# A MoE trunk kernel: expert outputs added to the residual stream in memory by a scatter

## The diff under test

The weight of every slot is computed once per layer, by 16 small matmuls of the slot map with the weights split into three bf16 parts, and applied as the scale of the copy of a block's output. The stream is stored to memory (`h_d`) tile by tile beside the router. Each block's scaled output is then added to `h_d` by one indirect DMA with an add, on GpSimd's queue; each scatter waits until the one before has landed. Padding slots point to spare rows: row 1024 of `xn_d` for the gather, and a row of their own behind the stream for the scatter. The table `y_d`, its initial filling of 7.5 MB, the gathers from it and the sums on VectorE are gone. Behind the last block the 8 tiles of the stream are loaded from `h_d` on SyncE's queue. The gather of rows runs two blocks ahead in place of one. Behind layer 0 the normed copy `xhat` moves from ScalarE to VectorE, three projection loads come behind the loads of the stream, and the first value tile starts one turn earlier. The store of the stream behind layer 0 is gone.

```diff
@@ -596,7 +583,7 @@
     @block.sync
     def _(sp):
         for t in range(T):
-            sp.dma_start(h0[:, t, :], x[0, t * P:(t + 1) * P, :]).then_inc(x_in[t], 16)
+            sp.dma_start(h0[:, t, :], x[0, t * P:(t + 1) * P, :]).then_inc(h_moved[t], 16)
             if t == 0:
                 sp.dma_start(gain_bc0[:, :], mix_norm[0:1, :].partition_broadcast(P)).then_inc(mix_in, 16)
             if t == 2:
...
@@ -535,6 +539,7 @@
         for t in range(T):
             sp.wait_ge(xn_done, T * L + t + 1)
             sp.dma_start(xn_d[t * P:(t + 1) * P, :], m["xn"][:, t % 2, :]).then_inc(xn_out[t % 2], 16)
+            sp.dma_start(h_d[t * P:(t + 1) * P, :], (h0, h1)[L][:, t, :]).then_inc(h_moved[t], 16)
         for q in range(2):
             sp.wait_ge(xn_out[q], 64 * (L + 1))
         sp.wait_ge(eid_done, L + 1)
...
@@ -546,43 +551,25 @@
 
             load_expert(sp, L, table(0, b), b, place, table(1, b))
 
-        def store_y(b, par):
-            sp.wait_ge(y_act, L * BLOCKS + b + 1)
-            sp.dma_start(y_d[bass.ds(b * P, P), :], m["y"][:, par, :]).then_inc(y_out[par], 16)
-
         def body(b, par, place, first, last):
             if not isinstance(b, int) or b + 3 < BLOCKS:
                 load_block(b + 3, later(place, 3))
-            if not first:
-                store_y(b - 1, 1 - par)
 
         def no_load(b, par, place, last):
             if not isinstance(b, int) or b + 3 < BLOCKS:
                 for s in range(3):
                     sp.sem_inc(block_in[s][place[0]], 32)
-            if last:
-                sp.sem_inc(y_out[par], 16)
-
-        def flush(b, par, place, last):
-            store_y(b - 1, 1 - par)
-            no_load(b, par, place, last)
-
-        def skip(b, par, place, last):
-            sp.sem_inc(y_out[1 - par], 16)
-            no_load(b, par, place, last)
 
         for b in range(1, 3):
             load_block(b, (b, 0))
-        sp.wait_ge(y_cleared, 16)
 
         def skip_two(b, place):
             for q in range(2):
-                sp.sem_inc(y_out[q], 16)
                 if not isinstance(b, int) or b + q + 3 < BLOCKS:
                     for s in range(3):
                         sp.sem_inc(block_in[s][(place[0] + q) % 3], 32)
 
-        blocks(sp, L, body, flush, skip, skip_two, lambda: store_y(BLOCKS - 1, 0))
+        blocks(sp, L, body, no_load, no_load, skip_two, lambda: None)
 
     def proj_load(sp, i):
         w = (w_v, w_k, w_q[0], w_o[0])[i // 4]
...
@@ -622,18 +609,20 @@
             if L == 0:
 
                 sp.wait_ge(consts, 1)
-                sp.dma_start(y_d[LEAST * P:, :].rearrange("(p b) (c n) -> p (b c) n", p=P, n=P),
-                             bc(ones[:, :].unsqueeze(1), [P, (BLOCKS - LEAST) * D // P, P])).then_inc(y_cleared, 16)
+                sp.dma_start(xn_d[S:S + 1, :].rearrange("o (c n) -> (o c) n", n=P), ones[0:K, :])\
+                  .then_inc(spare_rows, 16)
+                sp.dma_start(h_d[S:S + P, :].rearrange("p (c n) -> p c n", n=P),
+                             bc(ones[:, :].unsqueeze(1), [P, K, P])).then_inc(spare_rows, 16)
             sp_moe(sp, L)
             if L == 1:
                 break
 
             proj_load(sp, 0)
+            sp.wait_ge(y_all, 1)
             for t in range(T):
-                sp.wait_ge(y_added, t + 1)
-                sp.dma_start(h_d[t * P:(t + 1) * P, :], h0[:, t, :]).then_inc(h_moved[t], 16)
-                if t in (3, 5, 7):
-                    proj_load(sp, (t - 1) // 2)
+                sp.dma_start(h0[:, t, :], h_d[t * P:(t + 1) * P, :]).then_inc(h_moved[t], 16)
+            for i in range(1, 4):
+                proj_load(sp, i)
 
             for d, row in ((q2_d, HD), (q2_d, HD + 1), (k2_d, HD + 2), (k2_d, HD + 3)):
                 sp.dma_start(d[:, row, :].rearrange("h (c n) -> h c n", n=P),
...
...
@@ -695,8 +684,12 @@
             for t in range(T):
                 sp.wait_ge(oT_ps, t + 1)
                 sp.dma_start(h1[:, t, :], h_d[t * P:(t + 1) * P, :]).then_inc(h_moved[t], 16)
-        sp.wait_ge(used[1], M_MOE1[1] + BLOCKS)
-        sp.dma_start(fin_gain[:, :], final_norm.unsqueeze(0).partition_broadcast(P)).then_inc(gains_in, 16)
+        sp.wait_ge(y_all, 2)
+        for t in range(T):
+            sp.dma_start(h1[:, t, :], h_d[t * P:(t + 1) * P, :]).then_inc(h_moved[t], 16)
+            if t == 1:
+                sp.wait_ge(used[1], M_MOE1[1] + BLOCKS)
+                sp.dma_start(fin_gain[:, :], final_norm.unsqueeze(0).partition_broadcast(P)).then_inc(gains_in, 16)
         for t in range(T):
             sp.wait_ge(fin_done, t + 1)
             sp.dma_start(out[0, t * P:(t + 1) * P, :], fin_out[:, t % 4, :]).then_inc(out_done[t % 4], 16)
...
@@ -737,40 +731,59 @@
             pool.tensor_copy(idx_now[:, par:par + 1], m["tok_i"][:, bass.ds(b, 1)]).then_inc(idx_done, 1)
             pool.wait_ge(idx_done, L * BLOCKS + b + 1)
 
-            pool.tensor_tensor(idle[:, :], halfneg[:, 0:1], halfneg[:, 0:1], ALU.add).then_inc(idle_done, 1)
+            pool.tensor_tensor(idle[:, 0:1], halfneg[:, 0:1], halfneg[:, 0:1], ALU.add).then_inc(idle_done, 1)
             pool.indirect_dma_start(
                 out=m["xg"][:, par, :], out_offset=None, in_=xn_d[:, :],
                 in_offset=bass.IndirectOffsetOnAxis(ap=idx_now[:, par:par + 1].bitcast(U32), axis=0),
             ).then_inc(gathered[L][par], 16)
 
+        def scatter(b, par):
+            pool.wait_ge(y_act, L * BLOCKS + b + 1)
+            if not isinstance(b, int) or b >= 1:
+                pool.wait_ge(y_out[L][1 - par], 8 * (b + par))
+            pool.tensor_copy(idx_to[:, par:par + 1], m["to_i"][:, bass.ds(b, 1)]).then_inc(idx_to_done[L], 1)
+            pool.wait_ge(idx_to_done[L], b + 1)
+            pool.tensor_tensor(idle[:, 1:2], halfneg[:, 0:1], halfneg[:, 0:1], ALU.add)
+            pool.indirect_dma_start(
+                out=h_d[:, :], out_offset=bass.IndirectOffsetOnAxis(ap=idx_to[:, par:par + 1].bitcast(U32), axis=0),
+                in_=m["y"][:, par, :], in_offset=None, compute_op=ALU.add,
+            ).then_inc(y_out[L][par], 16)
+
         def body(b, par, place, first, last):
+            if not isinstance(b, int) or b + 2 < BLOCKS:
+                gather(b + 2, par)
+            if first:
+                pool.wait_ge(to_done, L + 1)
+                for t in range(T):
+                    pool.wait_ge(h_moved[t], 32 + 48 * L)
+            else:
+                scatter(b - 1, 1 - par)
+
+        def all_out(b, par):
+            pool.wait_ge(y_out[L][par], 8 * (b - par) + 16)
+            pool.tensor_tensor(idle[:, 2:3], halfneg[:, 0:1], halfneg[:, 0:1], ALU.add).then_inc(y_all, 1)
+
+        def no_gather(b):
+            if not isinstance(b, int) or b + 2 < BLOCKS:
+                count(pool, ((idx_done, idle_done), 1))
+
+        def flush(b, par, place, last):
+            scatter(b - 1, 1 - par)
             if not last:
-                gather(b + 1, 1 - par)
-
-        def skip(b, par, place, last):
-            if not last:
-                count(pool, ((idx_done, idle_done), 1))
+                pool.wait_ge(gathered[L][1 - par], 8 * (b + par) + 16)
+            all_out(b - 1, 1 - par)
+            no_gather(b)
+
+        def finish():
+            scatter(BLOCKS - 1, 0)
+            all_out(BLOCKS - 1, 0)
 
         gather(0, 0)
-        blocks(pool, L, body, skip, skip, lambda b, place: count(pool, ((idx_done, idle_done), 2)), lambda: None)
-
-        pool.wait_ge(y_out[0], 16 * 16 * (L + 1))
-        pool.wait_ge(y_out[1], 16 * 15 * (L + 1))
-
-        def gather_y(t):
-            if t >= 4:
-                pool.wait_ge(y_added, T * L + t - 3)
-            for j in range(2):
-                pool.indirect_dma_start(
-                    out=yg[t % 4][:, j, :], out_offset=None, in_=y_d[:, :],
-                    in_offset=bass.IndirectOffsetOnAxis(ap=pos_i[:, j, t:t + 1].bitcast(U32), axis=0),
-                ).then_inc(y_back[t % 4], 16)
-
-        for t in range(4):
-            gather_y(t)
+        gather(1, 1)
+        blocks(pool, L, body, flush, lambda b, par, place, last: no_gather(b),
+               lambda b, place: count(pool, ((idx_done, idle_done), 2)), finish)
+
         for t in range(T):
-            if t + 4 < T:
-                gather_y(t + 4)
             rsqrt_tile(pool, t)
 
     @block.gpsimd
...
@@ -871,8 +884,10 @@
             act.wait_ge(used[2], base[2] + b + 1)
 
             if not isinstance(b, int) or b >= 2:
-                act.wait_ge(y_out[par], y_count(L, b, par))
-            act.activation(m["y"][:, par, :], banks(5, 2), ACT.Copy).then_inc(y_act, 1)
+                act.wait_ge(y_out[L][par], 8 * (b - par))
+            if isinstance(b, int) and b == 0:
+                act.wait_ge(ws_done, L + 1)
+            act.activation(m["y"][:, par, :], banks(5, 2), ACT.Copy, scale=m["ws"][:, bass.ds(b, 1)]).then_inc(y_act, 1)
 
         mask = fresh_mask(act, L)
 
...
@@ -975,43 +985,32 @@
```

(186 more changed lines are left out.)

## What the kernel has to compute

```python
def hierarchical_moe(xn, wg, bg, we, be, w_gate, w_up, w_down):
    t = xn.reshape(N, D)                                  # N = 1024 tokens, D = 1024
    g_idx, g_prob = argmax / softmax of t @ wg + bg       # top-1 group of 4
    e_sel = (t @ we + be) of that group                   # 4 experts
    top_v, top_i = lax.top_k(e_sel, 2)
    top_w = jax.nn.softmax(top_v, axis=-1) * g_w
    gates = one_hot(expert_id) weighted by top_w          # (N, 16)
    h = jax.nn.silu(t @ w_gate[e]) * (t @ w_up[e]) * gates[:, e]
    return sum over e of h @ w_down[e]                    # D_EXPERT = 256

h = x
h = h + pool_mixer(rmsnorm(h), ...)                       # layer 0
h = h + hierarchical_moe(rmsnorm(h), ...)
k, v, F = shared_kv(h, ...)
h = h + forgetting_attention(rmsnorm(h), ..., k, v, F)    # layer 1
h = h + hierarchical_moe(rmsnorm(h), ...)
return rmsnorm(h, final_norm)
```

## The kernel as it stood

| | before |
|---|---|
| median of 3 runs | 1433.08 us (1430.7 to 1436.28) |
| the profiled execution | 1430.86 us, span 1429.1 us |
| mean granted TensorE clock | 0.932 |
| TensorE matmul busy | 1214.2 us (85%) |
| VectorE busy | 786.3 us (55%) |
| ScalarE busy | 680.1 us (48%) |
| GpSimd busy | 208.1 us (15%) |

### One profiled run, no edit

One profiled execution on the slowest core, in us unless ns is written; L12 is line 12 of the kernel. 1 busy time (PEld: TensorE's weight loads), 2 busy tenths in 40 slices (PEclk: granted clock), 3 DMA queues, 4 the chain that ended last, 5 costly groups with the idle time before them and its releaser, 6 DMA issues.

```text
span 1429.1 us, 24440 instructions
## 1 busy us (share of the span) xinstructions
PE 1214.2 (85%) x7414; PEld 1055.8 (74%) x7414; DVE 786.3 (55%) x1096; ACT 680.1 (48%) x1077; POOL 208.1 (15%) x362
## 2 busy tenths in 40 slices
PE   3894999999268999999869999998999599999930
PEld 3894787878266998787758888887999488787720
DVE  4456866765365322322158888886313756666827
ACT  3331865765265231212157777775103266666712
POOL 4001111111351220000001100110001111111026
PEclk8996999999769999999979999999999799999965
DMA  8812988985582354444655454441502199797837
GB/s 285 273 66 96 382 279 301 399 327 193 212 312 89 86 184 122 147 133 148 170 149 141 122 144 132 141 120 57 169 1 93 50 351 336 269 358 296 344 143 271
DMA packets 114952, 281.89 MB, mean 197 GB/s; under 512 B 15216, under 2 KB 48624, under 8 KB 114800
## 3 DMA queue, kind: packets, MB, share of 16 engines
q1 hardware_dynamic: 100576, 229.41, 47.4%
q0 software_dynamic: 14080, 50.34, 10.1%
q10 hardware_dynamic: 144, 0.52, 0.1%
HBM read 268.69 MB, written 74.45 MB: 240 GB/s over the span
## 4 chain that ended last, share of the span: by engine, by line
PE 72%; issue 7%; DVE 6%; DMA 5%; ACT 4%; POOL 3%; SPq 1%; ACTq 1%; POOLq 0%; DVEq 0%
PE ps L405 17%; PE ps L407 17%; PE ps L406 17%; PE ps L1538 5%; PE ps L1779 4%; PE ps L1766 3%; PE ps L1795 2%; PE ps L1767 2%; PE ps L1796 2%; DMA xn_d<-xn 2%; POOL yg L764 2%; PE ps L1554 1%; PE ps L1804 1%; DMA yg<-y_d,pos_i 1%; DVE w_lo L382 1%
## 5 line engine op out<-in xcount | busy, mean ns | idle before, releaser
L382 DVE TENSOR_TENSOR w_lo<-raw,w_hi 128x2048 fp32r<-128x2048 f32 x70 | 159.7, 2288 | 52.2 <-ACT w_hi L379 46.7
L405 PE MATMUL ps<-w_hi,xT_hi 128*128 128x512 f32 x368 | 151.8, 412 | 10.3 <-DVE w_lo L382 7.8
L407 PE MATMUL ps<-w_hi,xT_lo 128*128 128x512 f32 x368 | 145.3, 395 | 0.0
L406 PE MATMUL ps<-w_lo,xT_hi 128*128 128x512 f32 x368 | 143.9, 391 | 0.0
L379 ACT ACTIVATE w_hi<-raw 128x2048 fp32r<-128x2048 f32 x66 | 126.0, 1914 | 24.3 <-PE ps L407 24.0
L1448 DVE TENSOR_REDUCE neg_max<-ps 128x1 f32<-128x1024 f32 (+7 forms) x128 | 96.5, 755 | 39.7 <-PE ps L1768 27.2
L1072 ACT ACTIVATE group_hi<-ps 128x512 fp32r<-128x512 f32 (+2 forms) x192 | 87.7, 491 | 56.0 <-PE ps L1779 55.8
L1456 DVE TENSOR_TENSOR group_lo<-ps,group_hi 128x512 fp32r<-128x512 f32 (+2 forms) x192 | 100.3, 550 | 13.5 <-ACT group_hi L1072 12.0
L405 PE MATMUL ps<-hT_hi,w_hi 128*128 128x512 f32 x256 | 100.2, 391 | 2.1 <-issue 2.1
L406 PE MATMUL ps<-hT_lo,w_hi 128*128 128x512 f32 x256 | 99.7, 389 | 0.0
L407 PE MATMUL ps<-hT_hi,w_lo 128*128 128x512 f32 x256 | 99.7, 389 | 0.0
(11 more groups left out here) (237 smaller groups left out, 3183.3 us busy)
## 6 DMA issues: line engine op xcount, KB each, us to landing
raw<-in_w_gate SPq DMA_DIRECT2D x72, 512.0 KB
raw<-in_w_up SPq DMA_DIRECT2D x72, 512.0 KB
raw<-in_w_down SPq DMA_DIRECT2D x72, 512.0 KB
y_d<-y SPq DMA_DIRECT2D x46, 512.0 KB, 9.4
raw_third<-in_w_gate SPq DMA_DIRECT2D x32, 512.0 KB
raw_third<-in_w_up SPq DMA_DIRECT2D x32, 512.0 KB
raw_third<-in_w_down SPq DMA_DIRECT2D x32, 512.0 KB
xn_d<-xn SPq DMA_DIRECT2D x16, 512.0 KB, 2.6
```

The lines of the kernel that those rows point to most:

```text
L382: dve.tensor_tensor(w_lo[:, s, :], src, w_hi[:, s, :].bitcast(F32), ALU.subtract).then_inc(lo_done[s], 1)
L405: pe.matmul(o, a_hi, b_hi, start=first, stop=False)
L406: pe.matmul(o, a_hi, b_lo, start=False, stop=False)
L407: return pe.matmul(o, a_lo, b_hi, start=False, stop=last)
```

## Expected

The prediction took TensorE, about 9.5 us per block, to bound the experts, and the long path behind them to shrink: 1433 - 20 - 13 = 1400 us, 5 us allowed for lagging scatters, so 1405 us, between 1380 and 1480.

## Timing with the edit

Change in run time: +3.7%.

The kernel after the change takes 1487.26 us (median of 4 runs, 1477.29 to 1490.91) against 1433.41 us: the ratio is 1.0374, with a 95% interval of 1.0345 to 1.0403. It is 54 us slower, outside the forecast range of 1380 to 1480 us and on the other side of the forecast. The profiled execution is the fastest of the four, 1477.29 us, so the two traces differ by 46.4 us only.

The account below looks back on a forecast made before the run.

Parts of the forecast that it names:

- Transfers in the expert stage were taken as free as long as they keep up: Inside the experts TensorE is nearly always busy, about 9.5 us per block of 128 rows, so transfers there cost nothing.
- The gather that runs two blocks ahead was taken to be issued at once: At the experts' head, block 1's late gather is issued at once, ending a 10.87 us wait: some 5 us a layer.
- The named way to slower: In the experts, serial scatters of 12 us make each of 46 blocks 2.5 us longer: about 1515 us; slower 0.21.
- The scatter costs 8 us: Behind the experts, one adding scatter was estimated at 8 us, from an 8.0 us gather, plus 1.5 us to issue.
- About 20 us off the end: Behind the last layer's experts: first tile some 4 us earlier, seven tiles at 2.5 us less, loads landing in 3.3 us.
- About 13 us off behind layer 0: Behind layer 0's experts: first transposes start 7 us earlier, and tiles following each other sooner give another 6 us.
- At the head of the experts, 5 us gained and 5 us spent, in each layer: Block 1's earlier gather gains some 5 us; about 3.5 us of VectorE operations and 1.5 us of matmuls about cancel it.

## Looking back

### Why the prediction was wrong

The forecast was 1405 us, the measurement 1487.26 us. The main cause of the outcome: in the expert stages the gather of a coming block stands on GpSimd's queue behind the adding scatter of a finished one. In the trace GpSimd issued the two in the order of the program and waited 266.6 us at the scatters for expert outputs; only then came the scatter's issue (1.61 us), the gather's own issue and 9.2 us (median) until its rows landed. TensorE waited 60.5 us for those rows, and the two expert stages grew from 422.5 to 505.4 us: 56.0 us of it is more idle time of TensorE, and 26.9 us is the same matmuls at a lower granted clock (mean 0.97 and 0.92 in the two layers, where it had been 1.00 and 0.98). With the scatter issued one block later and nothing else changed, the whole kernel took 1428.76 us, 58 us less.

Order and length of the adding transfer are both in the loop. In layer 0 the 23 blocks took 245.0 us in the changed kernel and 206.9 before; with the scatter one block later they took 226.7, with the order kept and the add taken off (which leaves the sum out) 226.5, and with both 207.6. With the order and the wait kept but the scatter itself left out they took 213.7, so the order alone costs little: it costs through what it puts ahead of each gather.

Point by point:

- **Transfers in the expert stage were taken as free as long as they keep up.** This is the step that failed. It asked only whether a scatter lands within the time of a block, and by its landing it did (8.7 us against 9.40 us a block). It did not look at the order of the instructions on the engine that issues them. Before, a gather was issued as soon as a buffer was turned, at 253.41, 263.07 and 272.53 us, every 9.5 us or so. After, it needs an expert output to be finished first, which ties the coming block to a finished one: a loop of 23.70 us for two blocks, 11.85 a block.
- **The gather that runs two blocks ahead was taken to be issued at once.** It left early for the first four blocks only. From the fifth on, the deeper prefetch existed in the program's text and not in time: the instruction stood behind a wait for something later than its own.
- **The named way to slower: serial scatters that take 12 us each, 1515 us.** The direction and the size came near by chance, as the mechanism was another. With the scatters freed of the wait for one another (odd blocks sent to a region of their own and left out of the sum) and the order kept, layer 0's experts took 257.2 us and not less than 245.0. The serial landing becomes the limit only once the order is mended: then one scatter follows another by 11.23 us in the chain, and the stage takes 226.7 us; with that wait gone as well, 210.2.
- **The scatter costs 8 us, from a gather of the same size, and 1.5 us to issue.** It landed in 8.7 and took 1.61 to issue. But the estimate stopped at the landing: with the add off, the issue was 1.01 us in place of 1.61, the landing 6.4, and the gathers beside it landed in 7.6 us in place of 9.2. In this loop these small parts made 18.5 us of layer 0.
- **About 20 us off the end.** Right in size: from the last output copy to the end it is 35.2 us in place of 55.0, 19.8 less. The first tile's output scaling came about 6 us sooner behind the last output copy (17.0 in place of 23.0; about 4 was forecast), and the seven others took 1.8 us each in place of 3.9, 2.1 less (2.5 was forecast). The load of a tile was put at 3.3 us and took 9.1 (median of the 8 asked for together), so that the total came out so near is in part luck. A 6.80 us load of the final gain, now issued behind the first stream loads, and a store's landing of 7.71 us are in that chain; the forecast had neither.
- **About 13 us off behind layer 0.** Undersized, right in kind: from the last output copy to the gate matmuls it is 58.9 us in place of 77.8, 18.9 less. The first transposes started 5.0 us sooner behind the last output copy (7 was forecast), so 13.9 us came behind them (6 was forecast). No run tells how much of that is tiles that follow each other sooner and how much the norm's move to VectorE and the earlier value tile.
- **At the head of the experts, 5 us gained and 5 us spent, in each layer.** This held in layer 0 only. From the turn of block 0's rows to the first output copy it took 30.4 us in place of 29.9 there, and 25.8 in place of 20.4 in layer 1. The 10.87 us from which the gain was read is idle time of ScalarE, which stayed (11.24); TensorE itself had stood 4.26 us for block 1's rows in layer 0, and this is gone, as they were now asked for at 130.83 us. In its place the small VectorE operations put the first matmuls after 4.30 us of idle time, and most of those then ran 0.43 us apart, at a granted clock of 0.57 (mean of 136.5 to 140.5 us), where before they ran 0.23 us apart at 1.00; the 16 slot weight matmuls (0.85 us) followed. In layer 1 TensorE had not waited for block 1's rows before the change (it turned them at 1145.29, straight behind the matmul of 1145.06), so there was nothing to gain against the same cost (3.92 us of idle time, then matmuls 0.43 us apart).

The wait between scatters can't simply be dropped. The Trainium skill, "DMA: Bandwidth & Descriptors", section "Rules for kernel authors", says of an accumulating DMA that it reads its destination and writes it later, that another write landing in between is lost, and that one should wait for the earlier DMA's semaphore. No run here shows a lost sum, as the runs without the wait sent the two streams to separate memory. The same page of the Trainium skill, section "SWDGE vs HWDGE vs iDMA", binds accumulation during a DMA to GpSimd's queue; by that rule the scatter can't be moved to SyncE, where the plain store of before did not stand in the gathers' way. No run here tried it.

### What to carry to other kernels

When a transfer moves to another engine's queue, list what stands behind it there and what each entry waits for: an instruction that waits for a late result delays every prefetch behind it, and a prefetch depth counts only from the moment at which it can be issued. Look for the loop that this closes and add up its parts, here copy, issue, issue, landing, turn and matmuls, before asking about bandwidth. The wait itself is no cost while that loop stays shorter than the step of the busiest engine; when it is longer, the idle time can be followed by a lower clock, and the loss is more than the wait. The cheap remedy was to issue the late transfer one step later, when its input is long done. The next limit then was the serial wait of read-add-write transfers, whose landing and issue together must stay below the step (here 11.23 against 9.40 us), and the kernel came out at 1428.76 us, level with 1432.18 before (ratio 0.9956).

### What the runs showed of the hardware

A 512 KB indirect scatter with an add took 1.61 us to issue and 8.7 us to land (6.0 to 11.3) beside the weight loads; without the add it took 1.01 and 6.4 us. The gathers on the same queue landed in 9.2 us beside adding scatters, 7.6 beside plain ones and 6.4 with none. That an add makes the issue longer and slows its neighbours as well as itself was not expected. With the scatters freed of both waits the gathers landed latest, in 10.3 us, yet TensorE waited for none of them behind block 0. That removing a wait could make things worse was not expected either: with no wait between scatters the stage went from 245.0 to 257.2 us, which is one run and is not explained. Eight plain loads of 512 KB asked for within 4 us landed in 7.6 and 9.1 us (medians), where eight loads spread over 23 us landed in 3.3 us. And TensorE's granted clock was 0.50 of full speed, the level of 1.2 GHz, in the 5 us behind an idle time of 6.31 us, with matmuls 0.43 us apart in place of 0.23.
